# Running sums in PSUM and split weights in a stick-breaking sweep, with a reordered opening

## The edit

Scores live in banks 0 and 1 alone. The sums of Ln run on in banks 2 and 3 through all steps of a head pair: `within` adds the triangle (j >= s), and, once the weights' Exp has read the banks, `complement` adds the rest of the block (j < s, `stri`), so that they then hold the whole block. The third ACT pass is Exp of these sums into `Xb`; the weight is Exp(score) x Exp(sums), a multiply in SBUF, one head on DVE, one on POOL. There are three score buffers instead of two, one `Xb`, three RAW buffers instead of four, and jobs have banks 5, 6 and 7. Scores are issued two steps ahead, and jobs go into three places of a step.

```diff
-    banks = list(range(8)) if mode == 'open' else [6, 7]
+    banks = list(range(8)) if mode == 'open' else [5, 6, 7]
...
-        for frac in (0.35, 0.65):
+        for frac in (0.35, 0.35, 0.3):
...
+    def weights_half(e, t, hh):
+        cs = geo(t)[7]
+        e.wait_ge(sm['a_x'], t + 1)
+        e.tensor_tensor(out=wT[t % 2][:, hh, cs], in0=Ebuf[t % 3][:, hh, cs], in1=Xb[:, hh, cs],
+                        op=ALU.mult).then_inc(sm['a_w%d' % hh], 1)
...
         def scores(t):
-            if t >= 2:
-                pe.wait_ge(sm['a_w'], t - 1)
+            if t >= 1:
+                pe.wait_ge(sm['a_E'], t)
...
-        def tail(t):
...
-                ins = pe.matmul(bank(2 * (t % 2) + hh)[:, p0:512], negO[64 * hh:64 * hh + 64, :],
-                                CSb[(t - 1) % 2][64 * hh:64 * hh + 64, p0:512], start=False, stop=True, skip_group_check=True)
...
         def within(t):
...
+            if step == 0 and t:
+                pe.wait_ge(sm['a_x'], t)
...
-                ins = pe.matmul(bank(2 * (t % 2) + hh)[:, cs], negU[:], Lb[t % 2][:, hh, cs], start=False, stop=True,
+                ins = pe.matmul(bank(2 + hh)[:, cs], negU[:], Lb[t % 2][:, hh, cs], start=step == 0, stop=True, skip_group_check=True)
...
-        def column_sums(t):
+        def complement(t):
...
+            pe.wait_ge(sm['a_x'], t + 1)
             for hh in range(2):
-                ins = pe.matmul(bank(5)[64 * hh:64 * hh + 64, cs], gsum[:], Lb[t % 2][:, hh, cs], start=step == 0, stop=True,
+                pe.matmul(bank(2 + hh)[:, cs], stri[:], Lb[t % 2][:, hh, cs], start=False, stop=True, skip_group_check=True)
...
         scores(lo)
+        scores(lo + 1)
         for t in range(lo, hi):
-            if t + 1 < hi:
-                scores(t + 1)
-            tail(t)
-            some(n1)
             within(t)
-            column_sums(t)
+            some(na)
+            if t + 2 < hi:
+                scores(t + 2)
             if t > lo:
                 values(t - 1)
-            some(n2)
+            some(nb)
+            complement(t)
+            some(nc_)
...
-        def w_pass(t):
+        def x_pass(t):
             act.wait_ge(sm['a_u'], t + 1)
-            act.activation(out=wT[t % 2][:, :, cs], in_=zwide(t, cs), func=AF.Exp, **kw).then_inc(sm['a_w'], 1)
+            if t >= 1:
+                act.wait_ge(sm['a_w0'], t)
+                act.wait_ge(sm['a_w1'], t)
+            act.activation(out=Xb[:, :, cs], in_=ps[:, 2:4, cs], func=AF.Exp).then_inc(sm['a_x'], 1)
...
-                dve.tensor_copy(out=CSb[t % 2][:, cs], in_=bank(5)[:, cs]).then_inc(sm['a_cs'], 1)
...
+            weights_half(dve, t, 0)
```

```diff
-                                ('fs', 0, 2), ('fs', 0, 3), ('fr', 0, 2), ('fr', 0, 3), ('fh', 0, 2), ('fh', 0, 3), ('ft', 0, 2), ('ft', 0, 3),
-                                ('rt', 0)]
+                    ('ra', 0), ('fs', 0, 2), ('fs', 0, 3), ('fr', 0, 2), ('fr', 0, 3), ('fh', 0, 2), ('fh', 0, 3), ('ft', 0, 2),
+                    ('ft', 0, 3), ('rc', 0)]
...
-            if k == ('sv', 0, 0):
+            if k == ('fh', 1, 1):
                 res += [('ws', p) for p in ('sk', 'rk', 'rv', 'sv', 'rq', 'rg', 'sq')]
...
-        m = proj['sk'] + proj['rk'] + proj['rv'] + proj['sv'] + [(('kv', T), [])]
+        m = in_turn(proj['sk'], proj['rk']) + proj['rv'] + [(('kv', T), [])] + proj['sv']
```

More of the change, by code:

```diff
@@ L54 @@
 for T in (2, 3, 4, 5, MEMT, 6, 7):
-    for p in ([('xk', 0), ('xk', 1), ('xv', 0), ('xv', 1)] if T == MEMT else
+    for p in ([('xk', 0), ('xv', 0), ('xk', 1), ('xv', 1)] if T == MEMT else
               [(p, 0) for p in (OWN_PIECES if T % 2 else EVEN_PIECES)]):
@@ L86, in front_chain, with in_turn @@
         m[a][1].append((i - a, key))
+def in_turn(a, b):
+    return [x for pair in zip(a, b) for x in pair]
 def projection_mains(T, nxt):
@@ L93, in projection_mains @@
     if T == MEMT:
[L94 to L98, removed]
+        xk = [(('xk', T, h), [(1 + (h < 3), ('xkn', T, h)), (2 + (h < 3), ('xkm', T, h))]) for h in range(4)]
+        xv = [(('xv', T, b, nh), []) for nh in range(2) for b in range(2)]
+        m = [xk[0], xv[0], xk[1], xv[1], xk[2], xk[3], xv[2], xv[3]]
         m[-1][1].append((0, ('xkst', T)))
@@ L175, in with_followers, with with_tables @@
     return out
+def with_tables(mains):
+    for i, (key, fol) in enumerate(mains):
+        if key == ('rv', 1, 3):
+            fol.append((0, ('rb', 1)))
+        if key == ('rg', 1, 2):
+            fol.append((0, ('rs', 1)))
+    return with_followers(mains)
 GEO = [(vt, pr) for vt in (1, 3, 5, 7) for pr in range(4)]
@@ L347 @@
             PREV_READ[k] = ('xv', a, 1, 1) if a == MEMT else ('sv', a, k[2])
[L350 to L357, removed]
 class Tick:
@@ L395, in build_program @@
     bd64d = din("bd64", [128, 128], BF16)
-    gsumd = din("gsum", [128, 64], BF16)
+    strid = din("stri", [128, 128], BF16)
     kdecd = din("kdec", [128, 16], F32)
@@ L419, in build_program @@
     KV = sb("KV", [128, 32768], BF16)
[L420 to L421 removed]
+    AM = sb("AM", [128, 24576], BF16)
+    PR = sb("PR", [128, 47104], BF16)
     st = sb("st", [128, 128], F32)
@@ L428, in build_program @@
     bd64 = sb("bd64", [128, 128], BF16)
-    gsum = sb("gsum", [128, 64], BF16)
+    stri = sb("stri", [128, 128], BF16)
     gcols = sb("gcols", [128, 60], F32)
@@ L445, in build_program @@
     sqT = [AM[:, i * 2048:(i + 1) * 2048].rearrange("p (g t) -> p g t", g=4) for i in range(2)]
[L446 to L450, removed]
+    Ebuf = [AM[:, 4096 + i * 2048:6144 + i * 2048].bitcast(F32).rearrange("p (h t) -> p h t", h=2) for i in range(3)]
+    Lb = [AM[:, 10240 + i * 1024:11264 + i * 1024].rearrange("p (h t) -> p h t", h=2) for i in range(2)]
+    Xb = AM[:, 12288:14336].bitcast(F32).rearrange("p (h t) -> p h t", h=2)
+    wT = [AM[:, 14336 + i * 1024:15360 + i * 1024].rearrange("p (h t) -> p h t", h=2) for i in range(2)]
+    mixF = [AM[:, 16384 + i * 4096:20480 + i * 4096] for i in range(2)]
     mixT = [m.rearrange("p (k t) -> p k t", k=8) for m in mixF]
@@ L471, in build_program @@
     qkT = cut(4096).rearrange("p (a h t) -> p a h t", a=2, h=4)
-    sTm = [cut(1280) for _ in range(2)]
-    RAW = [cut(1024).bitcast(F32) for _ in range(4)]
+    sTm = cut(1280)
+    RAW = [cut(1024).bitcast(F32) for _ in range(3)]
     SQ = [cut(512) for _ in range(2)]
@@ L478, in build_program @@
     Sb = cut(512)
-    CSN = [cut(1024).bitcast(F32).rearrange("p (a b d) -> p a b d", a=2, b=4) for _ in range(2)]
-    assert at[0] <= 50176, at[0]
+    CSN = cut(1024).bitcast(F32).rearrange("p (a b d) -> p a b d", a=2, b=4)
+    assert at[0] <= 47104, at[0]
     rkb = rkbF.rearrange("p (b c) -> p b c", b=4)
@@ L501, in build_program @@
     xoT = xqT
[L502 to L505, removed]
+    assert at[0] <= 47104, at[0]
+    pb = [mixF[0][:, i * 512:(i + 1) * 512] for i in range(4)]
+    PBf = [x.bitcast(F32).rearrange("p (h m) -> p h m", h=2) for x in (AM[:, 0:1024], mixF[0][:, 2048:3072])]
+    SQX = [AM[:, 1024:1536], AM[:, 1536:2048], mixF[0][:, 3072:3584], mixF[0][:, 3584:4096]]
     hmT = KV[:, 0:16384].rearrange("p (o k t) -> p o k t", o=4, k=8)
@@ L512, in build_program @@
     WUc = [AM[:, 4096 + i * 4096:8192 + i * 4096].rearrange("p (k n) -> p k n", k=8) for i in range(2)]
-    WDc = [AM[:, 13312 + i * 4096:17408 + i * 4096].rearrange("p (f n) -> p f n", f=4) for i in range(2)]
+    WDc = [AM[:, 16384 + i * 4096:20480 + i * 4096].rearrange("p (f n) -> p f n", f=4) for i in range(2)]
     w_in_v = w_in.rearrange("(k p) n -> p k n", p=128)
@@ L553, in sp_program @@
     def sp_program(sp):
-        sp.dma_start(out=posi, in_=posd).then_inc(sm['const_ld'], 16)
-        sp.dma_start(out=invf, in_=invfd).then_inc(sm['const_ld'], 16)
         for b in range(2):
             sp.dma_start(out=XT[b][:], in_=x_rows(0, b)).then_inc(sm['x_ld%d' % b], 16)
-        for dst, src in ((gcols[:], gcols_d), (ident[:], identd), (bd64[:], bd64d), (kdec[:], kdecd), (qdec[:], qdecd),
-                         (negO[:], negOd), (tri[:], trid), (negU[:], negUd), (cmask[:], cmaskd), (gsum[:], gsumd), (dbias[:], dbiasd)):
+        sp.dma_start(out=ident[:], in_=identd).then_inc(sm['id_ld'], 16)
+        sp.dma_start(out=gcols[:], in_=gcols_d).then_inc(sm['id_ld'], 16)
+        sp.dma_start(out=posi, in_=posd).then_inc(sm['pi_ld'], 16)
+        sp.dma_start(out=invf, in_=invfd).then_inc(sm['pi_ld'], 16)
+        for dst, src in ((bd64[:], bd64d), (kdec[:], kdecd), (qdec[:], qdecd), (negO[:], negOd), (tri[:], trid), (negU[:], negUd),
+                         (stri[:], strid), (cmask[:], cmaskd), (dbias[:], dbiasd)):
             sp.dma_start(out=dst, in_=src).then_inc(sm['const_ld'], 16)
@@ L675, in pool_program @@
                 pool.wait_ge(sm['a_oc'], 16)
-                pool.wait_ge(sm['a_cs'], len(STEPS) - 16)
                 mlp_up(pool, 0)
-                full(pool, ('wo', 1, 3, 1))
-                mlp_down(pool, 0)
                 mlp_up(pool, 1)
```

(103 more changed lines are left out.)

159 lines of the change are left out of this document (80 added, 79 removed).

## The computation

```python
z = jnp.einsum('bhqd,bhkd->bhqk', qi, kf) * scale
mask = kpos[None, :] < qpos[:, None]
log_beta = jax.nn.log_sigmoid(z)
log_one_minus = jnp.where(mask, jax.nn.log_sigmoid(-z), 0.0)
tail = lax.cumsum(log_one_minus, axis=3, reverse=True) - log_one_minus
w = jnp.where(mask, jnp.exp(log_beta + tail), 0.0)
return jnp.einsum('bhqk,bhkd->bhqd', w, vf)
```

## Baseline

| what | value |
|---|---|
| median of 3 runs | 2052.17 us (2052.06 to 2081.35) |
| profiled execution, its time | 2055.31 us |
| its span on the slowest core (core 3) | 2053.7 us |
| PE busy | 1705.5 us (83%) |
| ACT busy | 1218.9 us (59%) |
| DVE busy | 1061.7 us (52%) |
| POOL busy | 289.9 us (14%) |
| mean granted PE clock, eight cores | 0.936 to 0.941 |

### Profiler output for the unedited kernel

One profiled execution on the slowest core, in us unless ns is written; L12 is line 12 of the kernel. 1 busy time (PEld: TensorE's weight loads), 2 busy tenths in 40 slices (PEclk: granted clock), 3 DMA queues, 4 the chain that ended last, 5 costly groups with the idle time before them and its releaser, 6 DMA issues.

```text
span 2053.7 us, 30376 instructions; the slowest of 8 cores (2041.8 to 2053.7 us)
## 1 busy us (share of the span) xinstructions
PE 1705.5 (83%) x9032; PEld 659.6 (32%) x9032; DVE 1061.7 (52%) x1718; ACT 1218.9 (59%) x1697; POOL 289.9 (14%) x333
## 2 busy tenths in 40 slices
PE   0676887798876898987587888898877899999999
PEld 0332332233222332322122233232233444444444
DVE  3568465656445446445356564565666244333337
ACT  0203556488876889889578778888732433333330
POOL 1343331133011021301101001001001000000000
PEclk9989999899988999999789999999888999999999
DMA  9821231212114411111710120020071702222214
GB/s 166 238 84 62 77 99 62 103 67 83 67 21 82 124 63 62 42 42 24 129 55 1 52 73 1 32 73 1 17 192 29 230 7 41 42 42 41 42 21 164
DMA packets 53194, 146.44 MB, mean 71 GB/s; under 512 B 5168, under 2 KB 26160, under 8 KB 46384
## 3 DMA queue, kind: packets, MB, share of 16 engines
q1 hardware_dynamic: 25392, 108.85, 15.6%
q0 software_dynamic: 27648, 35.65, 11.2%
HBM read 146.59 MB, written 32.51 MB: 87 GB/s over the span
## 4 chain that ended last, share of the span: by engine, by line
PE 64%; DVE 12%; issue 10%; ACT 6%; DMA 3%; POOL 1%; POOLq 1%; SPq 1%; DVEq 0%; ACTq 0%
PE ps L807 11%; PE ps L821 11%; PE ps L870 8%; PE ps L1099 5%; PE ps L1077 4%; PE ps L1110 4%; PE ps L859 4%; PE ps L1092 3%; PE ps L976 3%; DMA s_PR<-xv 3%; PE ps L1043 3%; PE ps L988 2%; PE ps L1121 2%; DVE s_AM L1615 2%; ACT s_AM L1267 1%
## 5 line engine op out<-in xcount | busy, mean ns | idle before, releaser
L1615 DVE CAST s_AM<-ps 128x512 bf16<-128x512 f32 (+3 forms) x304 | 196.8, 647 | 336.3 <-PE ps L1110 335.2
L1261 ACT ACTIVATE s_AM<-s_AM 128x1024 bf16<-128x1024 f32 (+2 forms) x320 | 315.2, 985 | 0.4
L1327 DVE TENSOR_TENSOR s_PR<-ps,s_PR 128x512 f32<-128x512 f32 x256 | 176.7, 691 | 268.3 <-PE ps L821 236.9
L1256 ACT ACTIVATE s_AM<-ps 128x1024 f32<-128x1024 f32 (+3 forms) x256 | 240.9, 941 | 93.7 <-PE ps L1081 50.6
L1267 ACT ACTIVATE s_AM<-ps 128x1024 bf16<-128x1024 f32 (+3 forms) x256 | 240.8, 941 | 79.4 <-PE ps L1099 73.3
L807 PE MATMUL ps<-s_KV,s_AM 128*128 128x512 bf16 x1024 | 223.7, 381 | 1.7 <-DVEq L1317 1.7
L821 PE MATMUL ps<-s_AM,s_KV 128*128 128x512 bf16 x1024 | 222.2, 379 | 0.0
L1173 ACT ACTIVATE s_PR<-ps 128x512 f32<-128x512 f32 x128 | 76.4, 597 | 225.0 <-PE ps L807 224.5
L870 PE MATMUL ps<-s_PR 128*128 128x512 bf16 x672 | 189.9, 391 | 24.1 <-DVE s_PR L1467 8.4
L1099 PE MATMUL ps<-s_AM,s_negU 128*128 128x512 bf16 (+3 forms) x640 | 190.8, 381 | 0.7 <-ACT s_AM L1261 0.3
L1077 PE MATMUL ps<-s_AM,s_KV 64*128 64x512 bf16 (+3 forms) x640 | 125.3, 385 | 42.3 <-ACT s_AM L1267 26.4
(11 more groups left out here) (141 smaller groups left out, 2221.7 us busy)
## 6 DMA issues: line engine op xcount, KB each, us to landing
s_PR<-wscr SPq DMA_DIRECT2D x33, 1024.0 KB, 5.9
s_PR<-xv SPq DMA_DIRECT2D x48, 512.0 KB, 4.3
out<-s_PR SPq DMA_DIRECT2D x32, 512.0 KB, 2.8
s_AM<-w_up POOLq DMA_DIRECT2D x16, 512.0 KB, 11.8
s_AM<-w_down POOLq DMA_DIRECT2D x16, 512.0 KB, 8.2
s_PR<-out SPq DMA_DIRECT2D x16, 512.0 KB, 18.7
s_KV<-w_in POOLq DMA_DIRECT2D x6, 1024.0 KB, 31.8
wscr<-s_KV SPq DMA_DIRECT2D x6, 1024.0 KB, 11.6
```

Source lines behind the costliest of these rows:

```text
L1256: act.activation(out=Ebuf[t % 2][:, :, cs], in_=zwide(t, cs), func=AF.Exp, **kw).then_inc(sm['a_E'], 1)
L1261: act.activation(out=Lb[t % 2][:, :, cs], in_=Ebuf[t % 2][:, :, cs], func=AF.Ln, bias=1.0).then_inc(sm['a_L'], 1)
L1615: dve.tensor_copy(out=CSb[t % 2][:, cs], in_=bank(5)[:, cs]).then_inc(sm['a_cs'], 1)
```

## Measured

The edit cost 5.1% of the run time.

The changed kernel is slower: 2164.7 and 2166.0 us, against a median of 2053.8 us before (four runs, one of them 2081.4); the ratio of the means is 1.051, 95% interval 1.036 to 1.066. Two more of its runs, which lift its median of four to 2191.6 us, are left out, since the cores of one die ran them at a lower granted clock. The profiled execution took 2164.7 us, its span on core 0 is 2163.2 us.

What follows compares the result with a forecast made beforehand. No engine was taken as full: work and waits in the TensorE, ScalarE and VectorE loop bound the sweeps, ScalarE's three passes the floor, transfers the opening. 2052 - 70 (sweeps) - 30 (opening) = 1952 us, range 1885 to 2025.

Steps and rivals of the forecast that it cites:

- TensorE saves 58 us, the sweeps 70: In the sweeps: complement 181 us replaces 239 us of TensorE matmuls; 58 us plus a third of the 35.5 us wait.
- fit beside ScalarE's Ln and next score Exp, and do not set the step: In the sweeps: GpSimd's 320 halves, some 370 us on an engine busy 9.4 of 200 us, cause no wait.
- The rival named: In the sweeps: single Xb delays each weight Exp, 0.4 us a step, 128 us, total 2150; slower by over 2%: 0.10.
- GpSimd's half at 1170 ns: In the sweeps: a GpSimd half takes its nearest row's 1170 ns, some 370 us for 320 halves.
- of about the same size: In the sweeps: VectorE trades its copy, 196.8 us, for a half multiply of about equal size.
- Opening 30 us: In the opening, where transfers dominate: tables cut to a quarter ahead of the first tiles save 30 us, not more.
- The wait for rows of x behind the weight stores: In the opening: the chain's second wait, 20.7 us, sits behind weight stores on its queue, which the change puts later.

## Looking back

### Why the prediction was wrong

The prediction summed 2052 - 70 (sweeps) - 30 (opening) = 1952 us; the change took 2165 us. The main cause is that the step now waits, in two places, for multiplies that come late out of in-order queues. A multiply is done in halves, one head of a step on VectorE and one on GpSimd. With the halves done at the same place, but waited for by neither ScalarE's third pass nor the values matmul, the kernel took 2031.5 us, so about 134 us go with the two waits; with the whole computation, the third pass free of the halves and the values two steps behind the triangle instead of one, it took 2039.8 us.

- *TensorE saves 58 us, the sweeps 70.* The size was right: the complement took 183.2 us, where 181 were forecast, and with no multiply at all the sweeps shrank from 1294 to 1219 us and the kernel to 1967.4 us. That it comes from TensorE's smaller work isn't shown: scores are issued earlier too, and in that run ScalarE idled 20.9 us before the largest group of its score Exps, for 93.7 before. Not foreseen: the values matmuls of the two heads took 153.5 us against 123.9 where they stood waiting for their halves; with the same waits and the halves in time they took 131.1.
- *The halves "fit beside ScalarE's Ln and next score Exp, and do not set the step".* This step failed. It set 370 us of work against an engine that was busy 9.4 of 200 us: a busy share, where a latency was asked for. A half's result is wanted about two ScalarE passes later, and it stands in one queue with woven jobs (projections and cross-attention of other tiles) that wait for TensorE and for transfers. ScalarE then idled 220 us before its third pass for halves, and TensorE 99 us before the values. In one place VectorE's half, 0.69 us long, held the next third pass up 8.75 us, because a row norm ahead of it waited for a DMA. Put ahead of the second share of those jobs, and no shorter for it, the halves gave 66 us back.
- *The rival named.* It had the third pass wait for GpSimd's half through the single Xb (the one tile between them), behind woven jobs, at 0.4 us a step, with 2150 us as its time, and the chance of slower was 0.10. It is what happened, but that its price came out is partly luck: the sweeps grew by 120 us, 0.375 us a step, net of the saving; over the sweeps with no multiply they grew by 195 us, 0.61 a step. VectorE's halves came late as well (75.8 of the 220 us). And it was only half the mechanism: a second Xb gave 35 us and no more, because TensorE still stood 106.7 us at the values, and ScalarE behind it.
- *GpSimd's half at 1170 ns, VectorE's "of about the same size" as the copy.* Too small: 1432 ns and 786 ns against the copy's 647. But length was not what cost most. Doing the halves with neither of the two waits cost 64 us (1967.4 to 2031.5), and ScalarE idled 57.8 us there in a third wait, for score buffers that the halves still had to read.
- *Opening 30 us.* 13 us came. The wait for rows of x behind the weight stores fell as forecast, from 20.7 to 7.1 us; the first one grew from 9.6 to 18.6 us, for a transfer right at the start, when the weights are loaded too. No run takes the opening apart.

One rival is left open: TensorE's granted clock, as a mean over the sweeps, was 0.93 before, 0.91 in the changed kernel, 0.92 with the two waits taken out and 0.94 with no multiply, and no run holds it fixed. Between 0.92 and 0.91 that is about 11 us of TensorE's 1046 us of work, an estimate, against 134 us.

### What to carry to other kernels

Moving work into a loop's handshake to an engine with idle time is priced by when its result comes, not by its busy share: look at what stands ahead of it in that engine's queue and what those jobs wait for, and give the result steps of slack for such waits. When one wait is loosened, look for the next one on the same producer before giving the idea up: here a second buffer gave 35 us, with the second wait loosened too 125 us, and a third wait, for the reuse of the score buffers, still stood with 61 us of ScalarE's idle time. If the price of the hand-off can't be had from rows, leave the handed-off work out in a run, and in another do it with nobody waiting for it: here the first gave 1967.4 us, so that 198 us hung on the hand-off, and the second 2031.5.

### What the runs showed of the hardware

VectorE is slower beside GpSimd's halves where it reads SBUF, and not where it reads PSUM. The square-and-sum of a row norm, with both inputs in SBUF, took 1219 ns in the mean before and 1453 ns in the changed kernel, and 1219 ns again with the multiplies left out or both halves put on VectorE; the scaling of that row norm took 749 ns before, 811 in the changed kernel and 750 with the multiplies left out. The copies and additions of VectorE that read one bank of PSUM stayed at 684 to 692 ns in the three.

```profile
L1394 DVE SCALAR_TENSOR_TENSOR s_PR<-s_PR 128x1024 bf16<-128x1024 f32 x32 | 46.5, 1453 | 0.8 <-DVE s_st L1609 0.5 <-DVE s_PR L1551 0.2
...
L1398 DVE TENSOR_SCALAR s_PR<-s_PR,s_st 128x1024 bf16<-128x1024 f32 x32 | 26.0, 811 | 3.0 <-ACT s_st L1214 3.0
...
L1563 DVE CAST s_PR<-ps 128x512 bf16<-128x512 f32 x32 | 22.1, 691 | 52.2 <-PE ps L1016 52.2
```

(Three groups of VectorE in the changed kernel: the row norm's two and a copy out of PSUM.) Few operations are hit, and these hard: the square-and-sum's median stayed at 1219 ns, while its longest rose from 1226 to 2303 ns. GpSimd's halves aren't the only cause of that: in the kernel before, with no halves, the square-and-sum of another row norm (34 operations between 35 and 806 us) had a longest of 2064 ns beside a median of 1220; what held it up there is open.

The Trainium skill, "SBUF — State Buffer", section "Who interferes with whom", says that a VectorE instruction with two SBUF inputs contends with a GpSimd instruction that reads SBUF, and that the pair of ports they share is an exclusive lock. The traces agree for the square-and-sum; the scaling, which reads one tensor and a scalar per row, isn't covered by that sentence and was slowed too. VectorE's half, with a median of 692 ns and a longest of 1811 ns, fits a lock better than a shared rate.

In the changed kernel the full-width halves (128x512) took 1532 ns on GpSimd and 845 ns on VectorE in the mean, a factor of 1.8, each beside the other. The Trainium skill, "GPSIMD Engine Reference", section "4.1 Engine selection", puts a two-input elementwise operation at about twice VectorE's time; these runs agree roughly.
